# A hybrid conv and attention block: K and Q rotated by VectorE, projection weights kept on chip for two chunks, weight stores split over two chunks

### What does this kernel compute?

```
h = rmsnorm(x) * g_mix
b, c, v, q, k, va, gate_c, gate_a = split(h @ w_in)        # 512 x6, 1024 x2 columns
y_c = (b * causal_dwconv3(c * v)) @ w_conv_out
q, k = rope(rmsnorm(q) * q_norm), rope(rmsnorm(k) * k_norm) # 4 heads x 2 x 64; norm over 64
y_a = rmsnorm((softmax(q0 k0') - lam * softmax(q1 k1')) va) @ w_attn_out   # block-causal, blocks of 64
x = x + (sigmoid(gate_c) * y_c + sigmoid(gate_a) * y_a) @ w_o
g, u = split(rmsnorm(x) * g_ffn @ w_gate_up)               # 2816 each
out = x + (silu(g) * u) @ w_down
rope(z) = z * cos + [-z2, z1] * sin                         # z1, z2: the halves of 64
```

### What does the change do?

It has three parts. (1) K and Q are rotated by DVE, straight from the PSUM bank, with three multiplies and an add; ACT's copy to `scrZ` and all of POOL's rotation are gone, and the bank is free when DVE has read it three times. The tables (TB) are made before the chunk's last steps of the chunk before instead of at its start, and the load of the cosines and sines (CJ) moves ahead too. (2) The twelve half-blocks of K, V, CV and Q are cast for chunk 0 into parts of `kT` and `Vs` that stay empty until chunk 2. They are issued first, in the order K, V, CV, Q, ahead of the seven casts into the slots; chunk 1 reads them in place, and they are stored in the scratch at the start of chunk 1. (3) Of the half-blocks of the feed-forward, the odd ones (17) are not stored in chunk 0; they are read as float32 and cast again in chunk 1, and stored then.

```diff
+MAIN = [H_K, H_K + 1, H_V, H_V + 1] + [H_CONV + n for n in range(6)] + [H_Q, H_Q + 1]
+LATE = [h for h in range(H_GU, NH) if h % 2 == 1]
 def norm_in(dense, j, at, step):
-    marks = {}
+    marks = {at if j > 1 else len(dense) - 2: [("TB", j, 0)]}
 # class Tables
             for hf in halves_of(kind, j, i):
+                if hf in MAIN and j <= 1:
+                    if j == 1 and hf not in self.main_at.values():
+                        self.main_at[kind, j, i, hf] = hf
+                    continue
...
+            self.cast.append(hf not in stored and hf not in MAIN)
+            if self.cast[n]:
+                casts[slot] += 1
+                self.landed.append(("c%d" % slot, 16 * casts[slot]))
+                if hf not in LATE or hf in passed:
+                    stored.add(hf)
...
+                passed.add(hf)
 # sync_program
+                for hf in halves_of(kind, j, i):
+                    if (kind, j, i, hf) in tb.main_at:
+                        sp.wait_ge(*landed(hf, j))
+                        nc.sync.dma_start(out=wsc_d[hf].rearrange("p (a b) -> p a b", a=2), in_=kept(hf)).then_inc(sm["ms"], 16)
 # pool_program
+            for hf in MAIN:
+                nc.gpsimd.dma_start(out=kept(hf), in_=wblk_d[hf].rearrange("p (a b) -> p a b", a=2)).then_inc(
+                    sm["m%d" % MAIN.index(hf)], 16)
             for n in range(NW):
                 cast(n)
             for kind, j, i in tb.order:
-                if kind in ("K", "Q"):
-                    po.wait_ge("z", n + 1)
-                    for hf in range(2):
-                        nc.gpsimd.tensor_tensor(out=t3[:, :, hf * 32:(hf + 1) * 32], in0=z3[:, :, 32 - hf * 32:64 - hf * 32], ...)
-                    nc.gpsimd.tensor_tensor(out=z3, in0=z3, in1=tabs[:, 2 * qk, i, :]..., op=ALU.mult)
-                    nc.gpsimd.tensor_tensor(out=z, in0=z, in1=rot[:], op=ALU.add)
 # act_program, K and Q
                     nc.scalar.activation(out=scrQ[:, n % 2, :], in_=bank(*key)[:], func=AF.Square).then_inc(sm["zs"], 1)
-                    nc.scalar.copy(out=scrZ[:, n % 4, :], in_=bank(*key)[:]).then_inc(sm["z"], 1)
 # dve_program, K and Q
                     ve.wait_ge("zs", n + 1)
+                    nc.vector.tensor_tensor(out=z3, in0=b3, in1=t0.unsqueeze(1).to_broadcast([128, 8, 64]),
+                                            op=ALU.mult).then_inc(sm["ro"], 1)
+                    nc.vector.tensor_tensor(out=r3[:, :, 0:32], in0=b3[:, :, 32:64],
+                                            in1=t1[:, 0:32].unsqueeze(1).to_broadcast([128, 8, 32]), op=ALU.mult).then_inc(sm["ro"], 1)
+                    nc.vector.tensor_tensor(out=r3[:, :, 32:64], in0=b3[:, :, 0:32],
+                                            in1=t1[:, 32:64].unsqueeze(1).to_broadcast([128, 8, 32]), op=ALU.mult).then_inc(sm["z"], 1)
                     nc.vector.tensor_reduce(out=ss8[:, q, 0, 8 * i:8 * i + 8], ...)
+                    nc.vector.tensor_tensor(out=z, in0=z, in1=rot[:], op=ALU.add).then_inc(sm["ro"], 1)
```

More of the change, by code:

```diff
@@ L49, in chunk_main @@
     q = [("Q", j, t) for t in range(4)]
-    return [("TB", j, 0),
-            ("K", j, 0), v[0], ("K", j, 1), v[1], ("K", j, 2), v[2], ("K", j, 3), v[3], c[0], ("RK", j, 0),
+    return [("K", j, 0), v[0], ("K", j, 1), v[1], ("K", j, 2), v[2], ("K", j, 3), v[3], c[0], ("RK", j, 0),
             yk[0], yk[1], c[1], c[2], c[3], tk[0], q[0], yk[2], tk[1], c[4], q[1], yk[3], tk[2], c[5], q[2], c[6], tk[3],
@@ L177, in whole_order @@
             out += [("NX", 0, t - 1), ("N", 0, t - 1)]
-    out += [("NX", 0, 3), ("N", 0, 3)] + chunk_main(0)
+    out += [("NX", 0, 3), ("N", 0, 3), ("TB", 0, 0)] + chunk_main(0)
     for it in range(NST + 1):
@@ L195, in whole_order @@
             dense = norm_in(dense, it + 1, at, 5 if it >= 1 else 3)
-            dense += [("CJ", it + 1, 0)] if it + 1 >= 2 else []
-            dense += chunk_main(it + 1)
+            dense += chunk_main(it + 1) + ([("CJ", it + 2, 0)] if it + 2 < NST else [])
         if it < NST:
@@ L302, in __init__ @@
         self.chunk_of = {}
+        self.main_at = {}
         held = {b: None for b in DENSE_BANKS}
@@ L330, in __init__ @@
             self.end_group[n] = self.group[kind, j, i] + 1
-        seen = set()
+        stored = set()
+        passed = set()
         self.cast = []
-        stores, loaded = [0] * NW, [0] * NW
+        casts, stores, loaded = [0] * NW, [0] * NW, [0] * NW
         self.landed = []
@@ L336, in __init__ @@
         self.store_of = {}
[L337 to L344, removed]
-            else:
-                loaded[n % NW] += 1
-                self.landed.append(("w%d" % (n % NW), 16 * loaded[n % NW]))
+        for n, (hf, r) in enumerate(self.loads):
+            slot = n % NW
+            self.cast.append(hf not in stored and hf not in MAIN)
[4 more added lines that the diff above has]
+                    stored.add(hf)
+                    stores[slot] += 1
+                    self.stored[n] = stores[slot]
+                    self.store_of[hf] = ("s%d" % slot, 16 * stores[slot])
+                passed.add(hf)
+            else:
+                loaded[slot] += 1
+                self.landed.append(("w%d" % slot, 16 * loaded[slot]))
+        for hf in MAIN:
+            self.store_of[hf] = ("ms", 16 * len(MAIN))
         self.xkey = {n: k for k, n in self.xuse.items()}
@@ L371 @@
 SEMS = ("cst", "su", "sg", "pi", "cs", "csj", "pe_d", "pe_s", "pe_p",
-        "sqx", "xn", "zs", "z", "kt", "v", "cu", "tg", "ta", "xsq", "rb", "tf", "ex", "mk", "oe", "osq", "sin", "lam",
-        "rx", "h1", "rq", "y", "tb", "cv", "mx", "ao", "am", "x1", "xa", "xq", "h2", "gs", "bg", "out", "oc", "on",
-        "pl") + tuple("w%d" % i for i in range(NW)) + tuple("c%d" % i for i in range(NW)) + tuple("s%d" % i for i in range(NW)) + tuple(
+        "ms", "sqx", "xn", "zs", "z", "kt", "v", "cu", "tg", "ta", "xsq", "rb", "tf", "ex", "mk", "oe", "osq", "sin", "lam",
+        "rx", "h1", "rq", "y", "tb", "cv", "mx", "ao", "am", "x1", "xa", "xq", "h2", "gs", "bg", "out", "oc", "on", "on1",
+        "ro") + tuple("w%d" % i for i in range(NW)) + tuple("c%d" % i for i in range(NW)) + tuple("s%d" % i for i in range(NW)) + tuple(
             "xr%d" % i for i in range(NXR)) + tuple("xo%d" % i for i in range(NXR)) + tuple(
-                "xd%d" % i for i in range(8)) + tuple("xs%d" % i for i in range(4))
+                "xd%d" % i for i in range(8)) + tuple("xs%d" % i for i in range(4)) + tuple("m%d" % i for i in range(len(MAIN)))
 def build_program():
@@ L471, in bank_bf, with kept, w512, landed @@
             return bank(*key)[:].bitcast(BF16)
+        def kept(hf):
+            n = MAIN.index(hf)
+            if n < 4:
+                return kT[:, n, 4 * T:8 * T].rearrange("p (a b) -> p a b", a=2)
+            if n < 6:
+                return kT[:, 2 * n - 8:2 * n - 6, 2 * T:4 * T]
+            flat = Vs[:, 8:32].rearrange("p a b c -> p (a b c)")
+            return flat[:, (n - 6) * 4 * T:(n - 5) * 4 * T].rearrange("p (a b) -> p a b", a=2)
+        def w512(hf, j, n):
+            if hf in MAIN and j <= 1:
+                return kept(hf)[:, n // 2, (n % 2) * 512:(n % 2 + 1) * 512]
+            return wS[:, tb.load[hf, j] % NW, n, :]
         def w_(hf, j, i):
-            return wS[:, tb.load[hf, j] % NW, i // 4, (i % 4) * 128:(i % 4 + 1) * 128]
+            return w512(hf, j, i // 4)[:, (i % 4) * 128:(i % 4 + 1) * 128]
+        def landed(hf, r):
+            return ("m%d" % MAIN.index(hf), 16) if hf in MAIN and r <= 1 else tb.landed[tb.load[hf, r]]
         def x_junk(j, t):
@@ L488, in sync_program @@
                 key = (kind, j, i)
+                for hf in halves_of(kind, j, i):
+                    if (kind, j, i, hf) in tb.main_at:
+                        sp.wait_ge(*landed(hf, j))
+                        nc.sync.dma_start(out=wsc_d[hf].rearrange("p (a b) -> p a b", a=2), in_=kept(hf)).then_inc(sm["ms"], 16)
                 for n in tb.first_at.get(key, []):
-                    if tb.cast[n]:
+                    if n in tb.stored:
                         hf = tb.loads[n][0]
@@ L501, in sync_program @@
                         hf = tb.loads[n][0]
-                        slot, count = tb.store_of[hf]
-                        sp.wait_ge("s%d" % slot, 16 * count)
+                        sp.wait_ge(*tb.store_of[hf])
                         nc.sync.dma_start(out=wS[:, n % NW], in_=wsc_d[hf].rearrange("p (k c) -> p k c", k=4)).then_inc(
@@ L562, in pool_program @@
             for kind, j, i in tb.order:
-                if kind in ("K", "Q"):
[L564 to L567, removed]
-                    po.wait_ge("z", n + 1)
-                    po.wait_ge("pl", 4 * n)
-                    po.wait_ge("tb", 8 * (j + 1))
-                    for hf in range(2):
[L572 to L582, removed]
+                if kind == "WO" and i >= 1:
                     po.wait_ge("xsq", 8 * j + i + 1)
@@ L614, in pe_program @@
```

(38 more changed lines are left out.)

### What does the profiler show before the change?

One profiled execution on the slowest core, in us unless ns is written; L12 is line 12 of the kernel. 1 busy time (PEld: TensorE's weight loads), 2 busy tenths in 40 slices (PEclk: granted clock), 3 DMA queues, 4 the chain that ended last, 5 costly groups with the idle time before them and its releaser, 6 DMA issues.

```text
span 2443.6 us, 48175 instructions; the slowest of 8 cores (2428.3 to 2443.6 us)
## 1 busy us (share of the span) xinstructions
PE 2228.3 (91%) x17024; PEld 1161.4 (48%) x17024; DVE 1073.6 (44%) x2235; ACT 1076.1 (44%) x1825; POOL 373.3 (15%) x380
## 2 busy tenths in 40 slices
PE   4688897679998999989999899998999989999899
PEld 2243443234454455535555355554555546555344
DVE  5656342274445544374343733337333272322342
ACT  3353332224443345435455355553556547665110
POOL 3323200041004200051001310022100131000100
PEclk9788999889998999999999999999999999999999
DMA  8746999736453444635345353453533434223654
GB/s 206 153 146 144 239 219 225 231 104 195 134 186 128 148 159 137 194 108 190 122 139 172 116 178 117 139 175 104 173 113 126 148 129 156 87 87 111 223 166 151
DMA packets 122057, 377.45 MB, mean 154 GB/s; under 512 B 13536, under 2 KB 14432, under 8 KB 121696
## 3 DMA queue, kind: packets, MB, share of 16 engines
q1 hardware_dynamic: 113040, 342.39, 42.9%
q0 software_dynamic: 8784, 31.99, 8.5%
HBM read 339.71 MB, written 66.58 MB: 166 GB/s over the span
## 4 chain that ended last, share of the span: by engine, by line
PE 71%; DVE 11%; DMA 8%; issue 5%; ACT 3%; POOL 1%; SPq 1%; DVEq 0%; ACTq 0%; POOLq 0%
PE bank L673 24%; PE bank L640 11%; PE ob L706 9%; PE bank L680 9%; PE sc L691 5%; PE bank L626 4%; DMA out<-xr 3%; PE bank L657 3%; DMA xr<-xT 2%; PE bank L651 2%; PE bank L645 2%; DVE scrU L990 2%; ACT Pb L814 1%; DMA wsc<-wS 1%; DMA xs<-x 1%
## 5 line engine op out<-in xcount | busy, mean ns | idle before, releaser
L673 PE MATMUL bank<-h,wS 128*128 128x512 bf16 x2816 | 650.5, 381 | 13.3 <-DVE big L1038 9.5
L814 ACT ACTIVATE Pb<-sc 128x768 bf16<-128x768 f32 (+3 forms) x576 | 520.0, 951 | 254.1 <-PE sc L691 252.9
L640 PE MATMUL bank<-h,wS 128*128 128x512 bf16 x1792 | 436.1, 393 | 32.6 <-ACT kT L760 21.0
L673 PEld LDWEIGHTS bank<-h,wS 128*128 128x128 bf16 x2816 | 266.6, 98 | 296.0 <-issue 21.1
L706 PE MATMUL ob<-Vs,Pb 128*128 128x129 bf16 x4224 | 333.7, 221 | 10.2 <-ACT oS L822 10.0
L680 PE MATMUL bank<-big,wS 128*128 128x512 bf16 x1408 | 328.7, 383 | 11.5 <-DVE xr L1043 10.0
L706 PEld LDWEIGHTS ob<-Vs,Pb 128*128 128x128 bf16 x4224 | 261.5, 98 | 105.5 <-issue 19.2
L640 PEld LDWEIGHTS bank<-h,wS 128*128 128x128 bf16 x1792 | 173.8, 100 | 245.9 <-issue 72.1
L572 POOL TENSOR_TENSOR rot<-scrZ,tabs 128x256 f32<-128x256 f32 x128 | 99.3, 796 | 1196.8 <-DVE tabs L942 786.3
L1030 DVE SCALAR_TENSOR_TENSOR scrM<-scrM,bank 128x512 f32<-128x512 f32 x176 | 120.8, 686 | 329.3 <-ACT scrM L807 329.1
L626 PE MATMUL bank<-wS,h 128*128 128x512 bf16 x768 | 195.6, 406 | 31.7 <-DVE scrU L979 16.7
(11 more groups left out here) (129 smaller groups left out, 1819.8 us busy)
## 6 DMA issues: line engine op xcount, KB each, us to landing
wS<-wsc SPq DMA_DIRECT2D x428, 512.0 KB, 3.7
wS<-wblk POOLq DMA_DIRECT2D x61, 512.0 KB, 12.8
wsc<-wS SPq DMA_DIRECT2D x61, 512.0 KB, 12.2
xr<-xT SPq DMA_DIRECT2D x64, 256.0 KB, 5.3
xr<-x1s SPq DMA_DIRECT2D x64, 256.0 KB, 4.2
out<-xr SPq DMA_DIRECT2D x64, 256.0 KB, 4.4
x1s<-big SPq DMA_DIRECT2D x56, 256.0 KB, 5.4
xs<-x SPq DMA_DIRECT2D x26, 512.0 KB, 4.5
```

What stands on the lines that cost most here:

```text
L640: ins = nc.tensor.matmul(bank(*key)[:], lhsT=w_(hf, j, o + k), rhs=h1[:, j % 2, k, :], start=(k == 0), stop=(k == 7))
L673: ins = nc.tensor.matmul(bank(*key)[:], lhsT=w_(H_GU + i, j, o + k), rhs=h2[:, k, :], start=(k == 0), stop=(k == 7))
L814: nc.scalar.activation(out=Pb[:, k % 4, :, 0:w], in_=sc[k % 2][:, :, 0:w], func=AF.Exp, scale=0.125).then_inc(sm["ex"], 1)
```

### How long did it take before?

| what | value |
|---|---|
| median of 3 runs (lowest, highest) | 2447.45 us (2444.22, 2485.95) |
| the profiled execution, its own time / its span | 2444.67 us / 2443.6 us |
| spans of the 8 cores in it | 2428.3 to 2443.6 us, clock 0.962 to 0.967 |
| busy: PE, DVE, ACT, POOL | 2228.3 (91%), 1073.6 (44%), 1076.1 (44%), 373.3 us (15%) |
| chain of waits that ended last: PE, DVE, DMA, issue, ACT, POOL | 71%, 11%, 8%, 5%, 3%, 1% |
| cast loads of weights, 512 KB each | 61, median 12.8 us to landing |
| stores of weights to the scratch, 512 KB each | 61, 12.2 us |
| loads of weights from the scratch, 512 KB each | 428, 3.7 us |
| PE waited for the DVE or ACT, 1000 to 1350 us, at the projections | 10.9 us: 5.6 (TK copied to `kT`), 2.9, 1.7, 0.7 |

### Did it help?

New time over old: 0.9742, so faster.

| | kernel before | changed kernel |
|---|---|---|
| median of its runs | 2444.07 us | 2384.24 us |
| fastest run | 2442.75 us | 2375.62 us |
| ratio of the two, 95% interval | | 0.9742, [0.9727, 0.9758] |
| profiled execution, its own time / its span | 2444.67 / 2443.6 us | 2384.24 / 2383.2 us |

What follows compares the result with a forecast made beforehand. TensorE was taken to bound the kernel nearly everywhere, so gains come only where it idles, at chunk starts and in the first 500 us: 2447 - 30 - 15 - 5 = 2397 us, between 2355 and 2440 us.

Steps and rivals of the forecast that it cites:

- the first term of the sum: At seven chunk starts, taking the rotation off POOL wins 4 to 5 us each, 30 us in all.
- the 11.4 us lost at a chunk start: PE's loss per chunk start, with DVE taken as the late engine; only 4 to 5 us of it counted as won.
- The stretching of DVE itself: At chunk starts, POOL's rotation stretches DVE's steps: 1.30 against 0.19 us; about 1.1 us back on each of some six K steps.
- The DMA term: Between 300 and 500 us, where DMA stands at 1.03 and 0.80, 17 fewer stores give back some 15 us.
- The second casts: The 17 second casts of feed-forward half-blocks fall into a stretch with room and cost nothing much.
- The 5 us for the projections' stores and reloads: Ahead of the 300 to 500 us stretch, the projections' stores and reloads give back another 5 us.
- The way to the slower side: DVE's added work and three bank reads delay PE 8 us more than saved per start: about 2501 us; chance of slower 0.07.

### Why the total came out near the forecast while one of its steps was wrong

The forecast was 2397 us, a gain of 50; the kernel took 2384 us, a gain of 60. Ratios below are to the kernel before; 1% is 24 us.

**The main cause of the measured outcome** is the removal of three delays ahead of PE, and the largest one is none of those that the forecast named: the tables of cosines and sines are now ready before a chunk begins. Moving only them, and the load they come from, took the kernel to 0.9886 of its time, 28 us of the 60. Before, DVE stood still 49.1 us in six waits for that load, 17.5 us at the start of chunk 2, because the load was issued behind other DMAs that waited, immediately before its use. With DVE rotating as well the kernel was at 0.983, 14 us more; the 16 stores put off to chunk 1 brought another 0.8%, 20 us, and with the kept projection weights the whole change stood at 0.9742.

**The step that failed** is the first term of the sum: 30 us over seven chunk starts, to come from taking the rotation away from POOL, since DVE gets back the time that POOL had stretched. The moved engine alone, with the tables late, took the kernel to 0.9964 [0.9929, 0.9999], 9 us. It did shorten PE's wait for the transposed K (21.0 to 8.8 us between 300 and 2100 us), but DVE's wait for the tables now kept the PSUM banks of the first K tiles occupied: PE stood 37.7 us at them, against 9.9 us with the tables early. With the tables early the rotation was worth 14 us. So the term held 9 to 14 us of the 30, and the early tables, for which the sum had nothing, held 28. That the total came out near is luck to this extent: both pieces together, 42 us, stood in for a term of 30 whose named cause gave less than half of it. Nor was the gain spread over seven starts: with the rotation and the early tables, 28 of the 42 us were won by the second norm of chunk 2, as the waits for the load also shrank from 17.5 us at chunk 2 to 4.3 at chunk 7.

The trace before had shown the wait: beside the rotation of POOL it names DVE's tables as what POOL waited for. The forecast read the 11.4 us lost at a chunk start as one loss of one engine, and did not ask what had ended DVE's own idle time there.

**The stretching of DVE itself was right, its size at one step overstated.** A step of the norm's chain falls from 1.30 us at its longest, 0.50 on average, to 0.19 us; the scaling of a tile falls from 847 to 684 ns, and DVE's busy time rises by 7.5 us in total although it took over 140 us. The forecast gave back 1.1 us on each of six steps of the chain for K; at the start of chunk 4 only three of the eight steps had lasted 1.30 us, and the eight together 6.7 us instead of 1.5, so 5.2 us came back. Where POOL was kept busy at every K and Q with additions nobody needed, DVE's busy time rose by 80 us and the whole kernel to 1.002. That number includes later casts in the first two chunks; in five rounds without casts the loss is 6 us each. So moving the rotation paid because POOL is silent beside it: the 140 us that DVE took on it had nearly paid before in stretched steps.

**The DMA term was right in kind and somewhat small:** 15 us forecast for fewer stores between 300 and 500 us, 20 measured by the ratios when all stores were put back into chunk 0 (14.6 between the two profiled executions). With stores of equal size that no slot of the weights waited for, the kernel was at 0.983 again, and the casts took 16.3 instead of 12.1 us to land; so the traffic is the cause, and not the slot that waits for its store. Whether SP's own wait before each such store adds to it was not tested. The number of stores was 16, not 17. The second casts were forecast to cost nothing much, and cost 3.5 us in the round of chunk 1.

**The 5 us for the projections' stores and reloads** are neither confirmed nor refuted: with them and without the put-off stores the kernel was at 0.9822, without either at 0.983, with overlapping intervals.

**The way to the slower side,** in which DVE's three reads of a bank hold PE back by 8 us more than is saved at each start, did not happen as a whole. (Its 64 us count eight starts, where the gain was counted over seven.) In the changed kernel PE does wait for these reads, 21.7 us in all, released by the write to `rot`. With the tables late this wait grew to 37.7 us between 300 and 2100 us and took back part of what the moved rotation saves; it was the early tables that kept it short.

The Trainium skill, page "SBUF — State Buffer", section "Who interferes with whom", says that a VectorE instruction with at most one SBUF input, outside its two-port modes, does not contend with GpSimd, and that one with two SBUF inputs contends with a GpSimd instruction that reads SBUF. The trace agrees: with GpSimd kept busy the multiply from PSUM stayed at 688 ns and the add of two SBUF tiles went from 680 to 999 ns. This is why a rotation from PSUM was a good form: the three of its four steps that read the bank, 1.51 of its 2.19 us, took the same time with GpSimd kept busy.

### What carries over to other kernels?

When an engine is late at a stage, look first at what ended its own idle time there, and only then at how long its steps take: a small load issued just before its use, in a queue whose issues wait for other things, held VectorE for 49 us in this kernel, and moving it ahead was worth more than moving a whole computation. Keep GpSimd silent in the stretch where VectorE has to be fast, and let VectorE read one operand from PSUM where it can. In a stretch where the DMA engines are full, bytes that can wait for a stretch with room are worth moving even if some are read twice.

### What did the runs show of the hardware that was not expected?

- Stretched steps of VectorE can last as long as GpSimd's instruction beside them: a 128x32 step took 0.19 us alone, up to 1.30 us beside rotations of 1.27 us and up to 0.76 us beside additions of 0.73 us.
- VectorE's sum over a 128x512 tile (one SBUF input) kept its 0.68 us in both kernels in which GpSimd worked, and so did multiplies with a PSUM operand. One SBUF tile as input was not always enough: the multiply of `scrU` by a value per partition (TENSOR_SCALAR, 128x512 float32) took 480 ns in the changed kernel, 675 ns with the additions and 623 ns in the kernel before.
- Sixteen more stores of 512 KB in a stretch at a DMA share near 1, with no slot waiting for them, made the stores land in 16.7 instead of 10.7 us and the casts in 16.3 instead of 12.1 us.
